# Reordering the head of a two-branch encoder kernel: x tiles, weights and the first projection units

**Trace summary.** One profiled execution on the slowest core, in us unless ns is written; L12 is line 12 of the kernel. 1 busy time (PEld: TensorE's weight loads), 2 busy tenths in 40 slices (PEclk: granted clock), 3 DMA queues, 4 the chain that ended last, 5 costly groups with the idle time before them and its releaser, 6 DMA issues.

```text
span 758.2 us, 13217 instructions; the slowest of 8 cores (756.5 to 758.2 us)
## 1 busy us (share of the span) xinstructions
PE 745.3 (98%) x4386; PEld 376.5 (50%) x4386; DVE 384.3 (51%) x639; ACT 254.3 (34%) x514; POOL 339.8 (45%) x514
## 2 busy tenths in 40 slices
PE   6899999999999999999999999999999999999998
PEld 5665454444444444454545545455455555555444
DVE  4775667776622112455557666575751212224655
ACT  3533444442211111333333333343421111115453
POOL 5333555558642433342435536466582342211544
PEclk9999999999999999999999999999999999999999
DMA  8999769858995564827547384474747354306643
GB/s 184 219 149 195 92 156 167 155 109 130 172 156 78 75 92 61 139 76 138 87 85 129 78 135 79 90 132 63 152 84 119 56 80 63 55 0 202 157 119 125
DMA packets 65907, 87.82 MB, mean 116 GB/s; under 512 B 30897, under 2 KB 34737, under 8 KB 65842
## 3 DMA queue, kind: packets, MB, share of 16 engines
q0 software_dynamic: 29792, 50.41, 45.1%
q1 hardware_dynamic: 36050, 36.57, 17.4%
HBM read 117.35 MB, written 11.36 MB: 170 GB/s over the span
## 4 chain that ended last, share of the span: by engine, by line
PE 93%; DMA 4%; POOL 1%; DVE 1%; issue 1%; ACT 0%; SPq 0%; DVEq 0%; ACTq 0%; POOLq 0%
PE ps L604 74%; PE ps L829 8%; PE ps L876 7%; DMA w<-w_in 2%; PE ps L882 2%; DMA wo<-x 2%; PE ps L745 1%; PE ps L575 0%; PE ps L781 0%; POOL sp L713 0%; POOL mT L595 0%; DVE hb L562 0%; DVE sg L894 0%; ACT hb L555 0%; DVE qT L897 0%
## 5 line engine op out<-in xcount | busy, mean ns | idle before, releaser
L604 PE MATMUL ps<-hB,w 128*128 128x512 bf16 (+1 forms) x912 | 156.5, 326 | 0.0
L604 PE MATMUL ps<-hA,w 128*128 128x512 bf16 (+1 forms) x816 | 143.6, 329 | 2.6 <-DVE hA L579 1.9
L604 PEld LDWEIGHTS ps<-hB,w 128*128 128x128 bf16 x912 | 77.1, 98 | 72.0
L604 PE MATMUL ps<-hB,hA 128*128 128x512 bf16 (+1 forms) x624 | 108.6, 326 | 0.0
L604 PEld LDWEIGHTS ps<-hA,w 128*128 128x128 bf16 x816 | 69.2, 98 | 69.0 <-issue 3.7
L808 DVE SCALAR_TENSOR_TENSOR tA<-tA,ps 128x512 f32<-128x512 f32 (+1 forms) x40 | 24.3, 609 | 141.5 <-PE ps L604 141.5
L604 PE MATMUL ps<-hA,mT 128*128 128x512 bf16 x400 | 91.4, 379 | 0.0
L811 POOL TENSOR_TENSOR mT<-tA,tB 128x512 bf16<-128x512 f32 (+1 forms) x40 | 44.0, 1109 | 84.4 <-DVE tB L808 84.0
L604 PEld LDWEIGHTS ps<-hB,hA 128*128 128x128 bf16 x624 | 52.8, 98 | 49.1
L805 ACT ACTIVATE tA<-ps 128x512 f32<-128x512 f32 (+1 forms) x40 | 21.3, 533 | 152.3 <-PE ps L604 147.5
L876 PE MATMUL ps<-wpg,x1T 128*128 128x512 bf16 (+2 forms) x296 | 61.7, 362 | 0.0
(11 more groups left out here) (131 smaller groups left out, 903.0 us busy)
## 6 DMA issues: line engine op xcount, KB each, us to landing
w<-w_in POOLq DMA_DIRECT2D x75, 256.0 KB, 7.3
hA<-w_in POOLq DMA_DIRECT2D x26, 256.0 KB, 8.0
hA<-x SPq DMA_DIRECT2D x10, 512.0 KB, 3.5
y<-hA SPq DMA_DIRECT2D x10, 512.0 KB, 3.8
mT<-w_in POOLq DMA_DIRECT2D x19, 256.0 KB, 8.7
wo<-x SPq DMA_DIRECT2D x9, 512.0 KB, 8.2
wpg<-x SPq DMA_DIRECT2D x8, 512.0 KB, 13.9
w<-w_b_out POOLq DMA_DIRECT2D x14, 256.0 KB, 5.5
```

Of the source, the lines that this page charges most:

```text
L604: ins_ = e.matmul(bk.ap[:, parts[0]:parts[1]], lhsT=w.ap[:, kk, :], rhs=act(kk), start=(kk == 0), stop=(kk == 7))
```

**Starting point.**

| | us |
|---|---|
| time, median of 3 runs | 759.61 (759.2 to 760.65) |
| the profiled execution's own time | 759.77 |
| its span, slowest core (all cores 756.5 to 758.2) | 758.2 |
| TensorE (PE) busy | 745.3 (98%) |
| VectorE (DVE) busy | 384.3 (51%) |
| GpSimd (POOL) busy | 339.8 (45%) |
| ScalarE (ACT) busy | 254.3 (34%) |
| chain that ended last, share of PE | 93% |
| chain, share of DMA | 4% |

**Reference program.**

```python
h   = rmsnorm(x) * g_pre
xa, ba, ca, za, xb, zb, ga, gb = split(h @ w_in)      # 8 sections of 1024 columns
ya  = ((ba * conv3(ca * xa)) * silu(za)) @ w_a_out     # causal conv of 3 tokens
d_g = trailing_mean_W(xb_g) - xb_g                      # W = 2, 4, 8, 16 by channel group
yb  = ((d_g @ w_grp[g]) * pool_scale * silu(zb)) @ w_b_out
m   = sigmoid(ga) * ya + sigmoid(gb) * yb
x1  = x + rmsnorm(m @ w_o) * g_post
out = x1 + (p @ w_ple) * sigmoid(x1 @ w_pgate)
```

**Modification.**

- Five x tiles are issued first; the weights of j = 0 wait until x tile 1 has landed, those of j = 1 follow in the same queue without a wait of their own; x tiles 5 to 7 wait for the sixth weight (j = 1, `w_ops[(0, 1, 1)]`), and the two fold weights wait for x tile 5.
- The copies of the transposed tiles of the first half go to ScalarE. The scaling of a tile is one VectorE instruction of 1,024 columns, except for tile 0. The power of the eight head tiles has a lower (earlier) key.
- The second block is worked as tile 4 alone and tiles 5 to 7 together, these for j = 0 in pieces of one tile.
- `grow` is no longer set to zero; the broadcast of the gain is a matmul over one row. A filler is one 512-column matmul in place of four of 128.
- `fold` gets its two target tiles from the load, with a lower key for the copies; the cost model has a DMA rate that varies over time.

```diff
-DMA_RATE = 0.30
+DMA_RATE = ((0.0, 0.36), (4.4, 0.20), (7.0, 0.33), (46.0, 0.30))
...
@@ -465,9 +469,7 @@
         OP('pool', f_idf2, 0.3, -30.8, ins=[idf], outs=[idf], tag='idf2')
         OP('dve', lambda e, d: d(e.tensor_copy(out=ident_b[:], in_=idf.ap[:, 128:256])), 0.3, -49.0, ins=[idf], outs=[res("ident")], tag='ident')
         
-        OP('dve', lambda e, d: d(e.memset(vT_[:].bitcast(F32)[:, 0:1024], 0.0)), 0.6, -60.0, outs=[res("vT_reg")], tag='grow0')
-        OP('dve', lambda e, d: d(e.memset(ones[:], 0.0)), 0.2, -47.0, outs=[res("ones")], tag='ones')
-        OP('dve', lambda e, d: d(e.memset(ones[0:1, :], 1.0)), 0.1, -46.9, ins=[res("ones")], outs=[res("ones")], tag='ones1')
+        OP('dve', lambda e, d: d(e.memset(ones[0:1, :], 1.0)), 0.1, -47.0, outs=[res("ones")], tag='ones')
 
         def f_c(e, d):
             e.memset(epsc[:], EPS)
@@ -486,10 +488,8 @@
 
         def warm(n):
             def f(e, d):
-                ins = None
-                for _ in range(n):
-                    ins = e.matmul(wb.ap[:, 0:128], lhsT=ident_b[:], rhs=ident_b[:], start=True, stop=True)
-                d(ins)
+                d(e.matmul(wb.ap[:, 0:n * 128].rearrange("p (a c) -> p a c", a=n), lhsT=ident_b[:], rhs=ident_b[:].unsqueeze(1).broadcast_to([128, n, 128]),
+                           start=True, stop=True))
             return f
         P.filler_dep = OP('pe', warm(4), 0.45, -35.0, ins=[res("ident")], opens=[wb], tag='warm')
         P.filler, P.filler_buf, P.filler_until = warm(4), wb, 12.5
@@ -541,10 +541,11 @@
         norm_ops = []
         early_tr = []
 
-        def norm(tl, key, key_load, pe_tr, load_after=(), hbs=None, hold=0.0, loaded=None):
+        def norm(tl, key, key_load, pe_tr, load_after=(), hbs=None, hold=0.0, loaded=None, ev='dve'):
             gi = tl.gi
             half = tl.blk.half
             hb = Buf(hbs or [p_hb], f"hb{gi}")
+            pk = -60.0 + gi if gi < 8 else key + 0.3
             if loaded is not None:
                 x, o = loaded
             else:
@@ -557,12 +558,13 @@
             OP('act', lambda e, d: d(e.activation(out=stats[:, gi, 1:2], in_=stats[:, gi, 0:1], func=AF.Identity, bias=epsc[:, 0:1], scale=1.0 / D)),
                0.39, key + 0.2, ins=[res(f"st0_{gi}"), res("consts")], outs=[res(f"st1_{gi}")], tag=f'ms{gi}')
             tl.pow = OP('pool', lambda e, d: d(e.tensor_tensor(out=stats[:, gi, 2:3], in0=stats[:, gi, 1:2], in1=mhalf[:, 0:1], op=ALU.pow)),
-               0.57, key + 0.3, ins=[res(f"st1_{gi}"), res("consts")], outs=[res(f"st2_{gi}")], tag=f'pow{gi}')
-            for h in range(2):
-                o = OP('dve', lambda e, d, h=h: d(e.scalar_tensor_tensor(
-                    out=hb.ap[:, h * 512:(h + 1) * 512], in0=x.ap[:, h * 512:(h + 1) * 512], scalar=stats[:, gi, 2:3],
-                    in1=gbc[:, h * 512:(h + 1) * 512], op0=ALU.mult, op1=ALU.mult)),
-                    dve_us(512), key + 0.4 + 0.05 * h, ins=[x, res(f"st2_{gi}"), res(f"gbc{h}")], outs=[hb], tag=f'hb{gi}')
+               0.57, pk, ins=[res(f"st1_{gi}"), res("consts")], outs=[res(f"st2_{gi}")], tag=f'pow{gi}')
+            cols = ((0, 512), (512, 1024)) if gi == 0 else ((0, 1024),)
+            for c0, c1 in cols:
+                o = OP('dve', lambda e, d, c0=c0, c1=c1: d(e.scalar_tensor_tensor(
+                    out=hb.ap[:, c0:c1], in0=x.ap[:, c0:c1], scalar=stats[:, gi, 2:3],
+                    in1=gbc[:, c0:c1], op0=ALU.mult, op1=ALU.mult)),
+                    dve_us(c1 - c0), key + 0.4 + 0.0001 * c0, ins=[x, res(f"st2_{gi}")] + [res(f"gbc{h}") for h in range(c0 // 512, c1 // 512)], outs=[hb], tag=f'hb{gi}')
                 norm_ops.append(o)
             hv = hT[half]
             if pe_tr:
@@ -576,8 +578,12 @@
                     d(ins)
                 o = OP('pe', f_tr, 0.6, key + 0.5, ins=[hb, res("ident")], opens=[tb], tag=f'tr{gi}')
                 tl.done_r = hreg(tl)
-                OP('dve', lambda e, d: d(e.tensor_copy(out=hv[:, :, tl.rel:tl.rel + 128], in_=tb.ap[:].bitcast(BF16).rearrange("p (k c) -> p k c", k=8))),
-                   0.7, key + 0.6, ins=[tb], outs=[hreg(tl)], tag=f'ev{gi}')
+                if ev == 'act':
+                    OP('act', lambda e, d: d(e.copy(out=hv[:, :, tl.rel:tl.rel + 128], in_=tb.ap[:].bitcast(BF16).rearrange("p (k c) -> p k c", k=8))),
+                       0.9, key + 0.6, ins=[tb], outs=[hreg(tl)], tag=f'ev{gi}')
+                else:
+                    OP('dve', lambda e, d: d(e.tensor_copy(out=hv[:, :, tl.rel:tl.rel + 128], in_=tb.ap[:].bitcast(BF16).rearrange("p (k c) -> p k c", k=8))),
+                       0.7, key + 0.6, ins=[tb], outs=[hreg(tl)], tag=f'ev{gi}')
                 if hbs is not None:
                     early_tr.append(o)
             else:
@@ -629,11 +635,12 @@
             bks = [bank() for _ in gs]
             gops = []
             if tilewise:
-                for n, tl in enumerate(k.tiles):
+                for n in tilewise:
+                    end = min([c for c in tilewise if c > n] + [len(k.tiles)])
                     for i, g in enumerate(gs):
-                        c0 = n * 128
-                        go = group(key + 1.73 * max(i, n) + 0.1 * n + 0.01 * i, bks[i], 128, (c0, c0 + 128), ws[g],
-                                   lambda kk, tl=tl: hv[:, kk, tl.rel:tl.rel + 128], [ws[g], hreg(tl)], n == 0, f'p1t_{j}_{k.b}_{g}_{n}')
+                        c0, c1 = n * 128, end * 128
+                        go = group(key + 1.73 * max(i, n) + 0.1 * n + 0.01 * i, bks[i], c1 - c0, (c0, c1), ws[g],
+                                   lambda kk, c0=c0, c1=c1: hv[:, kk, k.rel + c0:k.rel + c1], [ws[g]] + [hreg(t) for t in k.tiles[n:end]], n == 0, f'p1t_{j}_{k.rel // 128}_{g}_{n}')
                         gops.append(go)
             else:
                 for i, g in enumerate(gs):
@@ -729,11 +736,10 @@
                                                              op0=ALU.mult, op1=ALU.mult)),
                dve_us(N), ke + 1.9, ins=[sw, zb, res("sml")], outs=[areg("q", j, k)], after=early_tr if j >= 6 and k.half == 0 else (), tag='q2')
 
-        def fold(jp, wt, key, pools):
-
-            ws = []
+        def fold(jp, wt, ws, key):
+
             for c in range(2):
-                w = Buf(pools, f"wf{jp}{c}")
+                w = ws[c]
                 for hh in range(2):
                     bk = bank()
 
@@ -748,12 +754,10 @@
                     OP('pe', f, 8 * mm_us(128), key + 0.45 * (2 * c + hh), ins=list(wt) + [res(f"wgrp{jp}")], opens=[bk], tag=f'fold{jp}')
                     OP('act' if hh else 'dve', (lambda e, d, bk=bk, hh=hh, w=w: d(e.copy(out=w.ap[:, 4 * hh:4 * hh + 4, :], in_=bk.ap[:].rearrange("p (k c) -> p k c", k=4)))) if hh else
                        (lambda e, d, bk=bk, hh=hh, w=w: d(e.tensor_copy(out=w.ap[:, 4 * hh:4 * hh + 4, :], in_=bk.ap[:].rearrange("p (k c) -> p k c", k=4)))),
-                       act_us(512) if hh else dve_us(512), key + 0.45 * (2 * c + hh) + 0.5, ins=[bk], opens=([w] if hh == 0 else []), outs=([w] if hh else []), tag='foldev')
+                       act_us(512) if hh else dve_us(512), key - 30.0 + 0.45 * (2 * c + hh), ins=[bk], outs=[w], tag='foldev')
                 j = 2 * jp + c
                 OP('sp', lambda e, d, w=w, j=j: d(e.dma_start(out=wfold[j * 128:(j + 1) * 128, :].rearrange("p (k c) -> p k c", k=8), in_=w.ap[:])), 0.42, key + 4.0,
                    ins=[w], outs=[res(f"wfold{j}")], dma=0.26, sem=f"stwf{j % 2}", tag=f'stwf{j}')
-                ws.append(w)
-            return ws
 
         def hist_fold(key):
             bk = bank()
@@ -909,13 +913,13 @@
         OP('sp', lambda e, d: d(e.dma_start(out=grow[0:1, :], in_=g_pre[0:1, :])), 0.4, -39.0, outs=[r_vreg], dma=0.02, sem="ld_g", tag='ldg', seq='x')
         gb = [bank(), bank()]
         for h in range(2):
-            OP('pe', lambda e, d, h=h: d(e.matmul(gb[h].ap[:], lhsT=ones[:], rhs=grow[:, h * 512:(h + 1) * 512], start=True, stop=True)),
+            OP('pe', lambda e, d, h=h: d(e.matmul(gb[h].ap[:], lhsT=ones[0:1, :], rhs=grow[0:1, h * 512:(h + 1) * 512], start=True, stop=True)),
                1.7, -30.0 + h, ins=[res("ones"), r_vreg], opens=[gb[h]], tag='gbc_mm')
             OP('dve', lambda e, d, h=h: d(e.tensor_copy(out=gbc[:, h * 512:(h + 1) * 512], in_=gb[h].ap[:])), dve_us(512), -29.0 + h,
                ins=[gb[h]], outs=[res(f"gbc{h}")], tag='gbc_cp')
 
-        for n, tl in enumerate(H1.tiles[:4]):
-            norm(tl, -20.0 + n, -38.0 + n + (1.0 if n else -1.5), True, loaded=(x0, x0_load) if n == 0 else None)
+        for n, tl in enumerate(H1.tiles[:5]):
+            norm(tl, -20.0 + n, -38.0 + n + (1.0 if n else -1.5), True, loaded=(x0, x0_load) if n == 0 else None, ev='act', hbs=[p_hb, p_hq] if n > 2 else None)
         def f_t0(e, d):
             e.memset(ptail[:], 0.0)
             d(e.memset(tails[:], 0.0))
@@ -940,14 +944,15 @@
             for g in secs:
```

(54 more changed lines are left out.)

**Effect.** Run time stayed within half a per cent, up by 0.23%.

| | before | after |
|---|---|---|
| time, median of 21 runs each | 760.04 us | 762.35 us |
| ratio of times | | 1.0023, 95% interval 1.0015 to 1.0032 |
| the profiled execution's own time | 759.77 us | 761.45 us |
| its span, slowest core (all cores) | 758.2 (756.5 to 758.2) | 759.8 (755.9 to 759.8) |
| TensorE busy | 745.3 us | 749.3 us |

What follows compares the result with a forecast made beforehand. TensorE, busy 98% of the span, was taken to bound the kernel. Early losses of 4.7 us become 1.2, plus 0.3 for an earlier start: 3.8 us off 759.6, so 755.8 us, range 753.4 to 758.9.

Steps and rivals of the forecast that it cites:

- What bounds the kernel: Whole kernel: TensorE bounds it, busy 98% of the span, with matmul on matmul from 25.8 us on.
- the 4.7 us lost between 14.4 and 25.8 us behind late x tiles: Early projections: of 11.4 us, TensorE loses about 4.7 in gaps as norms wait for x tiles; 1.2 would remain.
- the forecast of 7.5 us for tile 1: Start of the kernel: with five x tiles loading alone, tile 1 should land near 7.5 us.
- that of 12 us for tile 4's landing: Start of the kernel: with five x tiles loading alone, tile 4 should land near 12 us.
- First useful matmul near 14 us and 0.3 us to be won there: First projection: stays near 14 us, bound by the gain broadcast; the dropped memset advances that by up to 0.9, counted 0.3.
- None to 1 us at the last three tiles: Tiles 5 to 7: gaps of none to 1 us, their 5 us chain to hA having tile 4's work ahead.
- the sum: Whole kernel: 4.7 us lost becomes 1.2, plus 0.3 for the earlier start, so 3.8 us off 759.6.
- The strongest way to slower: Start: first weight near 18 us instead of 14, tiles 5 to 7 idling TensorE 2 us more: 761.5 us; slower 0.06.

**Why the prediction was wrong.**

The forecast was 3.8 us faster, 755.8 us; measured is a ratio of 1.0023, 1.7 us slower. The main cause of the slower time is a stop of TensorE inside a group of matmuls near 39 us, on five of eight cores for 0.46 to 2.38 us, which the old kernel does not have, with half the clock behind it on two of them (1.63 us more). It hangs on a place in TensorE's instruction stream and on how late a transfer of the instruction queue comes. The fillers are matmuls near the start that nothing reads. With only these put back to four small ones each, which lengthens the stream by 51 matmuls, the stop left this place, smaller ones came near 23 us on six cores, and the ratio fell from 1.0023 to 1.0012: about half of the loss, with intervals that overlap. The other half is read from traces alone, as a wait for the late tile 5. Where tiles 5 to 7 were also released earlier, the same undoing was worth 3.3 us (ratio 1.0053 to 1.0009, intervals apart), and lengthening the stream with one-column matmuls, the fillers left wide, was worth 3.0 us (1.0053 to 1.0014). In the old kernel the wide fillers alone made no stop and cost nothing (759.9 us, ratio 0.9996), as TensorE came to the same place 3 us or more after the transfer. So the rest of the change, with its other order of loads and work, is needed for the stop as well.

That the missing thing is an instruction fetch is inferred from the 16 KB transfers of the instruction queue: in the kernel after, TensorE went on 2.3 to 2.5 us after the start of one of them on all five cores that stopped, and did not stop where the transfer was at 36.5 to 37.0 us. Over seven profiles it went on 2.2 to 3.2 us after one at 27 stops. The Trainium skill, "Runtime: NRT & Kernel Launch", section "Instruction fetch mechanics", has instruction memory refilled in 16 KiB blocks of 256 instructions over a DMA queue, the crossing of a block "mostly hidden". The block size agrees (36 transfers, 0.59 MB). The distance of the two places seen is near it: 118 pairs of weight load and matmul, 236 instructions without the waits between them. "Mostly" agrees as well, as the slowest core has no other stop inside a group up to its end; at this place the crossing was not hidden. There 128-column units use a pair up in 56 ns (16 matmuls in 0.89 us) and the DMA engines are full (104% to 115% from 37 to 39 us on the five cores, as the profile counts it).

Point by point:

- **What bounds the kernel, and the 4.7 us lost between 14.4 and 25.8 us behind late x tiles: right.** The gaps of TensorE after its first projection and up to 30 us fell from 3.5 to 0.5 us in the mean of eight cores. (The 4.7 us hold 3.8 us of such gaps on that core and, for each of six gaps, a tail of 0.16 us of the last matmul ahead of it.) Tile 1 was squared at 8.1 us and tile 4 at 16.8 us; the forecast of 7.5 us for tile 1 was near, that of 12 us for tile 4's landing can't be told apart, as ScalarE had other work first.
- **First useful matmul near 14 us and 0.3 us to be won there: missed.** The first projection came at 15.6 us in the mean against 14.2 before. The broadcast of the gain did come 1.8 us earlier (5.34 for 7.16 us), but two more transposes stand ahead of that matmul (0.9 us of useful work), and the weights, first issued at 8.0 us, landed near 15.5 us. Net 0.5 us lost instead of 0.3 won. Issuing the weights from the start, with the small fillers, brought it to 14.5 us and the gaps to 1.6 us.
- **None to 1 us at the last three tiles: missed, 1.4 us in the mean and up to 2.8.** The forecast took earlier tiles for granted all along the list. Tiles 5 and 6 were squared when they were before (28.9 and 31.3 us for 28.8 and 30.7), as nearly the same volume had to pass full DMA engines first: by 28.5 us the x and weight queues of core 1 had moved 5.6 MB, and 5.9 MB in the old kernel. The old kernel had weights and tiles left to work on until then, the new one had worked ahead and waited. Releasing them two weights earlier did not bring them sooner (29.0 us): their first packets moved at 24.0 to 24.7 us, 3.4 to 4.4 us after the issue.
- **Nothing outside data, weights and waits was in the sum: the step that failed most.** The forecast put a stop without a wait, and the clock behind stops, at nothing. The stop inside a group was 0.9 us in the mean of the eight cores, and half the clock behind stops about 0.7 (1.63 us on two cores; on two more, behind waits for data of 2.32 and 2.52 us, an estimate of 1.3 us from the lengthened rows). The old kernel had half the clock on one core.
- **The mean was priced, not the slowest of eight.** By the terms above the cores would on average end within a few tenths of before, and they do (mean span 757.7 for 757.4 us). The gain is there in the fastest core (0.7 us) and the median (0.2 us); the time follows the core on which the stops meet, 760.1 us for 758.6 us.
- **The strongest way to slower** named weights and tiles 5 to 7 coming late, 761.5 us. Its second half did happen (1.4 us in the mean for 2), but the first projection was 1.4 us late, not 4, and the stop inside the group did the rest. That its number is close is luck.

Not settled: how much of the time the stop ahead of tile 5 costs. It is read from traces (with the small fillers the two slowest cores had it at 2.4 and 2.5 us and ended 2.6 to 6.2 us behind the others, the slower of them with a wait of 1.88 us for a weight at 214 us as well), and no run took it away. Such waits for weights, of 0.35 to 1.9 us at 210 to 219 us, stand in the profiles of both kernels and of all variants on one to three cores each, and why they come isn't shown. Why the instruction transfer comes at 36.5 to 39.5 us here and at 29.9 to 34.0 before isn't shown either. The evictions on ScalarE, the undivided scaling on VectorE and the reserved tiles of `fold` were not tried alone.

**What to carry to other kernels.**

Ahead of a reordering by arrival, ask of each tile whether the full DMA engines can bring it earlier at all: moving four tiles up leaves the fifth where it was, and the work done ahead ends in a wait in front of it. Where "issue" stands before a matmul in the middle of a group, count instructions and look at the instruction queue; dense stretches of short matmuls under full DMA engines are where it happened here, and some fifty matmuls more or less far ahead moved it. Where a metric takes the slowest core, read the spans of all cores, over several executions: the mean can stand still while the slowest gets worse.

**What the runs showed of the hardware.**

- A stop of TensorE of 1.8 to 2.5 us was followed on cores 1, 4 and 6 of the kernel after by some 3 us at half the clock (1.2 GHz) with TensorE fully busy; a stop of 1.83 us on core 3 was not. On cores 1 and 4 the clock made the stop dearer by 1.63 us over 93 matmuls (8.69 for 7.06 us).
- Matmuls that nothing reads, 25 us ahead, changed the time of a kernel by 3.0 us through the length of the stream: 51 one-column ones more, beside 17 wide ones, brought the ratio from 1.0053 to 1.0014.
- Where TensorE stopped inside a group without a wait, it went on 2.2 to 3.2 us after the start of a 16 KB transfer of the instruction queue (27 stops in six profiles).
- With tiles 5 to 7 released earlier, loads issued on the sync queue at 20.2 to 21.3 us had no packet moved before 24.0 us on any core, 3.4 to 4.4 us after the issue, while the GpSimd queue had 106% of the engines (core 3, 22 to 24 us). Issued at 23.5 to 24.9 us, they had their first packet after 1.0 to 1.8 us. The Trainium skill, "DMA: Bandwidth & Descriptors", section on queues, rings and completion order, has each engine take turns between the queues that have work, packet by packet. Between 22 and 24 us this trace shows no turn for the x tiles (whether their descriptors were ready by then isn't shown); in the kernel before, from 8 to 16 us, the two queues had 55% and 49% of the engines side by side, as by turns.
